# A norm's second sum of squares by a product with the squared weight, and two matmul tiles taken in turns by pairs of k

### What does this kernel compute?

```python
x = x + jnp.einsum('bsf,fd->bsd', u, w_ff2[l])      # first block, called x2 below
return rms_norm(x, norm_final)
...
h = modulate(rms_norm_2(x, norm1_w[l]), shift1, scale1)   # second block
proj = jnp.einsum('btd,de->bte', h, w_in[l])
...
def rms_norm(x, g):
    y = xf * lax.rsqrt(jnp.mean(xf * xf, axis=-1, keepdims=True) + EPS)
    return (y * g.astype(jnp.float32)).astype(x.dtype)
```

### What was edited?

x2 is no longer multiplied by `norm_final` ahead of the transposes. The weight is multiplied into the column gain that is applied behind them, in each bank of transposed activations. ScalarE squares x2 bank by bank into PSUM; VectorE multiplies these squares by the squared weight and sums them in the same instruction. The squared weight is computed once, early in the feed-forward layer. The transposes are ordered by bank of k, not by half of the tokens. Seven extra matmuls (`keep_warm`) ahead of the feature tiles go. The two first feature tiles, there and ahead of the query projection, are multiplied in turns, two values of k of one and then two of the other.

```diff
-            for tt in range(TT):
-                act.wait_ge(S("x2_done"), 2 * tt + 2)
-                sums(xres[:, tt, :], tt, D, over_xg, s_(SS["fin"]), S("squares"))
-                for b in (2 * tt, 2 * tt + 1):
-                    act.wait_ge(S("x2_weighted"), b + 1)
-                    nc.scalar.activation(over_z[:, b * 512:(b + 1) * 512], bank[b][:, :], ACT.Square,
-                                         accum_out=in2_sq[:, b:b + 1]).then_inc(S("in2_sq"), 1)
+            for b in range(4):
+                act.wait_ge(S("x2_done"), b + 1)
+                nc.scalar.activation(bank[b][:, :], xres[:, b // 2, (b % 2) * 512:(b % 2 + 1) * 512], ACT.Square,
+                                     accum_out=fin_parts[:, b:b + 1]).then_inc(S("fin_sq"), 1)
...
-            for tt in range(TT):
-                for b in range(4):
+            for b in range(4):
+                name, n = acc_freed("in2_T", b)
+                pe.wait_ge(S(name), n)
+                for tt in range(TT):
                     pe.wait_ge(S("in2_right" if b >= 2 else "in2_left"), tt + 1)
...
             ada_row(8)
-            keep_warm(7, bank[3][:, :])
-            for n in range(2):
-                f_tile_wide((T_IN2_F + n) % R, T_IN2_F + n + 1, bank[2 + n][:, :], None if n else "in2")
+            two_wide(T_IN2_F, 2, "in2")
...
+            def two_wide(base, at, turned):
+                for k in range(0, KC, 2):
+                    for n in range(2):
+                        f_tile_wide((base + n) % R, base + n + 1, bank[at + n][:, :], turned, range(k, k + 2))
...
-            for n in range(2):
-                f_tile_wide((T_WQ + n) % R, T_WQ + n + 1, bank[4 + n][:, :], None if n else "wq")
+            two_wide(T_WQ, 4, "wq")
...
+                if i == 1:
+                    v.wait_ge(S("consts1_in"), 64)
+                    own(ttt(fin_w2, tmp, tmp, ALU.mult)); own.sync()
...
+            def both_part(b):
+
+                v.wait_ge(S("fin_sq"), b + 1)
+                stt(bank[b][:, :], bank[b][:, :], 1.0, fin_w2[:, (b % 2) * 512:(b % 2 + 1) * 512], ALU.mult, ALU.mult,
+                    accum_out=in2_sq[:, b:b + 1]).then_inc(S("in2_sq"), 1)
+                v.wait_ge(S("in2_sq"), b + 1)
+                part = both_parts[:, b:b + 1]
+                own(stt(part, fin_parts[:, b:b + 1], EPS, in2_sq[:, b:b + 1], ALU.mult, ALU.add)); own.sync()
+                if b % 2 == 0:
+                    own(tsc(part, part, 1.0 / D, EPS * EPS, ALU.mult, ALU.add))
+                else:
+                    stt(rs("n1", b // 2), part, 1.0 / D, both_parts[:, b - 1:b], ALU.mult, ALU.add)\
+                        .then_inc(S("both_sq"), 1)
...
             x2_add(0)
-            x2_weigh(0)
             x2_add(1)
-            both_squares(0)
-            x2_weigh(1)
+            both_part(0)
+            x2_add(2)
+            both_part(1)
+            x2_add(3)
+            both_part(2)
             left_half(0)
-            both_squares(1)
+            both_part(3)
```

More of the change, by code:

```diff
@@ L72, in acc_freed @@
     if group == "in2_T":
-        return (("in2_left", 1), ("in2_right", 1), ("x2_weighted", 4), ("x2_weighted", 4))[bank]
+        return (("in2_sq", 1), ("in2_sq", 2), ("ffn_lo", N_FFN), ("ffn_lo", N_FFN))[bank]
     if last == "merged_T":
@@ L92 @@
 for _name, _n in [("mix", 8), ("mlp", 8), ("n1", 8), ("n2", 8), ("ygain", 8), ("bada", 32), ("c", 8),
-                  ("convw", 8), ("convb", 2), ("ba", 2), ("bx", 2), ("lam", 2), ("balpha", 4), ("sgb", 8)]:
+                  ("convw", 8), ("convb", 2), ("ba", 2), ("bx", 2), ("lam", 2), ("balpha", 4), ("sgb", 8), ("nfin", 8)]:
     COLS[_name] = (_at, _at + _n)
@@ L118 @@
 TURNS = ["mix", "y", "mlp", "in2", "merged", "wq"]
-SQUARES = ["mix", "lru", "att", "mlp", "fin", "sgv", "wq"]
+SQUARES = ["mix", "lru", "att", "mlp", "sgv", "wq"]
 ROOTS = ["mix", "hg", "lru", "att", "in20", "in21", "fin", "sgv", "gla", "wq0", "wq1",
@@ L334, in build @@
         in2_sq = st[:, 40:44]
+        fin_parts, both_parts = st[:, 16:20], st[:, 12:16]
+        fin_w2 = xg.rearrange("p a b -> p (a b)")[:, 0:D]
         SS = dict(mix=0, lru=1, att=2, mlp=3, fin=4, n1=5, sgm=6, sgv=7, n2=8, last=9, sgs=10, out=10)
@@ L513, in _ @@
                 nc.gpsimd.tensor_tensor(rs("n1", tt), rs("n1", tt), neghalf[:, 0:1], ALU.pow).then_inc(S("roots"), 1)
-            root(S("squares"), squared("fin"), s_(SS["fin"]), rs("fin"), 1.0 / D)
+            root(S("fin_sum"), 1, s_(SS["fin"]), rs("fin"), 1.0 / D)
             pool.wait_ge(S("in2_left"), 2)
@@ L773, in _ @@
             units(T_FFN, N_FFN)
-            over_xg = xg.rearrange("p a b -> p (a b)").rearrange("p (a d) -> p a d", a=TT)
-            over_z = zF.rearrange("p a b -> p (a b)")
+            for b in range(4):
+                act.wait_ge(S("x2_done"), b + 1)
+                nc.scalar.activation(bank[b][:, :], xres[:, b // 2, (b % 2) * 512:(b % 2 + 1) * 512], ACT.Square,
+                                     accum_out=fin_parts[:, b:b + 1]).then_inc(S("fin_sq"), 1)
             for tt in range(TT):
-                act.wait_ge(S("x2_done"), 2 * tt + 2)
-                sums(xres[:, tt, :], tt, D, over_xg, s_(SS["fin"]), S("squares"))
-                for b in (2 * tt, 2 * tt + 1):
-                    act.wait_ge(S("x2_weighted"), b + 1)
-                    nc.scalar.activation(over_z[:, b * 512:(b + 1) * 512], bank[b][:, :], ACT.Square,
-                                         accum_out=in2_sq[:, b:b + 1]).then_inc(S("in2_sq"), 1)
-            for tt in range(TT):
-                act.wait_ge(S("in2_sq"), 2 * tt + 2)
                 act.wait_ge(S("roots"), rooted(f"in2{tt}"))
-                nc.scalar.activation(xn[:, tt, 512:1024], bank[2 * tt + 1][:, :], ACT.Copy, scale=rs("n1", tt))\
+                nc.scalar.activation(xn[:, tt, 512:1024], xres[:, tt, 512:1024], ACT.Copy, scale=rs("n1", tt))\
                     .then_inc(S("in2_right"), 1)
@@ L1011, in first_two, with f_tile_wide @@
                             between(n - base)
-            def f_tile_wide(slot, count, dst, turned=None):
+            def f_tile_wide(slot, count, dst, turned=None, ks=range(KC)):
                 pe.wait_ge(lo_done, count)
-                for k in range(KC):
+                for k in ks:
                     if turned and k % 2 == 0:
@@ L1401, in _ @@
                 ada_columns(g, 64)
-            for tt in range(TT):
-                for b in range(4):
+            for b in range(4):
+                name, n = acc_freed("in2_T", b)
+                pe.wait_ge(S(name), n)
+                for tt in range(TT):
                     pe.wait_ge(S("in2_right" if b >= 2 else "in2_left"), tt + 1)
-                    if tt == 0:
-                        name, n = acc_freed("in2_T", b)
-                        pe.wait_ge(S(name), n)
                     for j in range(2):
@@ L1411, in _ @@
                                                    xn[:, tt, k * P:(k + 1) * P], ident[:, :])
-                    if tt:
-                        last.then_inc(acc_ready, 1)
+                last.then_inc(acc_ready, 1)
             ada_row(8)
-            keep_warm(7, bank[3][:, :])
-            for n in range(2):
-                f_tile_wide((T_IN2_F + n) % R, T_IN2_F + n + 1, bank[2 + n][:, :], None if n else "in2")
+            two_wide(T_IN2_F, 2, "in2")
             for n in range(2, N_IN2_F):
@@ L1719, in _ @@
             stt(tiny[:, 0:2], c_("lam"), -1.0, c_("lam"), ALU.mult, ALU.max).then_inc(S("lam_abs"), 1)
+            own(ttt(c_("n1"), c_("n1"), c_("nfin"), ALU.mult))
             v.wait_ge(S("mix_row"), 1)
@@ new lines, in x2_add @@
+            def x2_add(b):
+                filled("ffn", b, T_IN2_F)
+                stt(x_half(b), bank[b][:, :], rs("mlp", b // 2), x_half(b), ALU.mult, ALU.add).then_inc(S("x2_done"), 1)
+            def both_part(b):
[10 more added lines that the diff above has]
+                        .then_inc(S("both_sq"), 1)
@@ L2016, in left_half @@
             def left_half(tt):
                 v.wait_ge(S("roots"), rooted(f"in2{tt}"))
-                tsc(xn[:, tt, 0:512], bank[2 * tt][:, :], rs("n1", tt), None, ALU.mult).then_inc(S("in2_left"), 1)
+                tsc(xn[:, tt, 0:512], xres[:, tt, 0:512], rs("n1", tt), None, ALU.mult).then_inc(S("in2_left"), 1)
             x2_add(0)
-            x2_weigh(0)
             x2_add(1)
-            both_squares(0)
-            x2_weigh(1)
+            both_part(0)
+            x2_add(2)
+            both_part(1)
@@ L2025, in _ @@
+            x2_add(3)
+            both_part(2)
             left_half(0)
-            both_squares(1)
+            both_part(3)
+            parts = fin_parts.rearrange("p (a b) -> p a b", b=2)
+            ttt(s_(SS["fin"]).unsqueeze(2), parts[:, :, 0:1], parts[:, :, 1:2], ALU.add).then_inc(S("fin_sum"), 1)
             left_half(1)
@@ L2478 @@
         columns(a["lru_ba"][0]), columns(a["lru_bx"][0]), columns(a["lru_lambda"][0]), columns(a["b_alpha_2"][0]),
```

(2 more changed lines are left out.)

### What does the profiler show before the change?

One profiled execution on the slowest core, in us unless ns is written; L12 is line 12 of the kernel. 1 busy time (PEld: TensorE's weight loads), 2 busy tenths in 40 slices (PEclk: granted clock), 3 DMA queues, 4 the chain that ended last, 5 costly groups with the idle time before them and its releaser, 6 DMA issues.

```text
span 1354.1 us, 27266 instructions
## 1 busy us (share of the span) xinstructions
PE 1339.2 (99%) x9107; PEld 1171.5 (87%) x9107; DVE 768.4 (57%) x1627; ACT 714.8 (53%) x1147; POOL 1053.3 (78%) x466
## 2 busy tenths in 40 slices
PE   9999999999999999999999999999999999999997
PEld 8798999998788887899999988888888888888886
DVE  5765333336327534299970588888887878411113
ACT  7455655555375455345556544444455555556654
POOL 6665788886888867868888777777777777788885
PEclk9999999999999999999999999999999999999999
DMA  7555677773657544745555554455554555565552
GB/s 296 200 182 187 241 278 282 281 259 126 240 194 272 200 156 148 249 143 183 180 180 182 176 167 170 156 169 170 169 168 162 169 170 165 199 227 197 188 196 98
DMA packets 73137, 263.26 MB, mean 194 GB/s; under 512 B 8224, under 2 KB 9120, under 8 KB 72704
## 3 DMA queue, kind: packets, MB, share of 16 engines
q1 hardware_dynamic: 73088, 262.62, 56.3%
HBM read 259.97 MB, written 2.62 MB: 194 GB/s over the span
## 4 chain that ended last, share of the span: by engine, by line
PE 91%; POOL 2%; issue 2%; DVE 2%; ACT 1%; DMA 1%; SPq 0%; POOLq 0%; ACTq 0%; DVEq 0%
PE bank L1041 16%; PE bank L1043 15%; PE bank L1042 15%; PE bank L1022 10%; PE bank L999 7%; PE bank L1001 7%; PE bank L1000 7%; PE bank L1023 5%; PE bank L1564 3%; POOL wlo L473 2%; PE bank L1026 1%; PE bank L1025 1%; PE bank L1185 1%; DMA raw<-stream 1%; PE bank L1546 1%
## 5 line engine op out<-in xcount | busy, mean ns | idle before, releaser
L473 POOL TENSOR_TENSOR wlo<-raw,whi 128x1024 fp32r<-128x1024 f32 x432 | 1038.7, 2417 | 273.9 <-ACT whi L551 272.5
L551 ACT ACTIVATE whi<-raw 128x1024 fp32r<-128x1024 f32 x432 | 456.0, 1057 | 318.2 <-PE bank L1043 253.9
L1041 PE MATMUL bank<-whi,xhl 128*128 128x512 f32 x792 | 314.1, 397 | 1.0 <-POOL wlo L473 0.4
L1043 PE MATMUL bank<-whi,xhl 128*128 128x512 f32 x792 | 308.9, 390 | 0.0
L1042 PE MATMUL bank<-wlo,xhl 128*128 128x512 f32 x792 | 308.2, 389 | 0.0
L999 PE MATMUL bank<-xhl,whi 128*128 128x256 f32 x896 | 255.1, 285 | 0.9 <-DVE xhl L1650 0.7
L1000 PE MATMUL bank<-xhl,whi 128*128 128x256 f32 x896 | 253.5, 283 | 0.0
L1001 PE MATMUL bank<-xhl,wlo 128*128 128x256 f32 x896 | 253.4, 283 | 0.0
L1022 PE MATMUL bank<-xhl,whi 128*128 128x512 f32 x616 | 222.1, 399 | 1.0 <-DVE xhl L1645 1.0
L1041 PEld LDWEIGHTS bank<-whi,xhl 128*128 128x128 f32 x792 | 148.7, 188 | 33.1 <-DVE xhl L1896 1.1
L1043 PEld LDWEIGHTS bank<-whi,xhl 128*128 128x128 f32 x792 | 148.6, 188 | 31.9
(11 more groups left out here) (332 smaller groups left out, 1496.5 us busy)
## 6 DMA issues: line engine op xcount, KB each, us to landing
raw<-stream SPq DMA_DIRECT2D x432, 512.0 KB, 3.3
arena<-ada SPq DMA_DIRECT2D x48, 512.0 KB, 4.4
arena<-rows SPq DMA_DIRECT2D x5, 512.0 KB, 7.5
xs<-x SPq DMA_DIRECT2D x2, 512.0 KB, 6.8
arena<-rows SPq DMA_DIRECT2D x1, 1024.0 KB, 6.7
x_spill<-xs SPq DMA_DIRECT2D x1, 1024.0 KB, 6.5
xs<-x_spill SPq DMA_DIRECT2D x1, 1024.0 KB, 6.8
arena<-hgmask SPq DMA_DIRECT2D x1, 512.0 KB, 7.4
```

What stands on the lines that cost most here:

```text
L473: nc.gpsimd.tensor_tensor(wlo[:, slot, :], raw[:, slot, :], whi[:, slot, :].bitcast(F32), ALU.subtract).then_inc(lo_done, 1)
L551: nc.scalar.activation(whi[:, slot, :], raw[:, slot, :], ACT.Copy).then_inc(hi_done, 1)
L1041: nc.tensor.matmul(bank[b][:, :], ah[:, ts], whi[:, slot, cs], start=start, stop=False)
L1043: last = nc.tensor.matmul(bank[b][:, :], al[:, ts], whi[:, slot, cs], start=False, stop=final)
```

### How fast was the old version?

| | before |
|---|---|
| median of 3 executions | 1354.79 us (1354.57 to 1355.46) |
| profiled execution, span | 1354.1 us |
| TensorE matmul busy | 1339.2 us (99%) |
| GpSimd busy | 1053.3 us (78%) |
| VectorE busy | 768.4 us (57%) |
| ScalarE busy | 714.8 us (53%) |
| chain that ended last | TensorE 91%, GpSimd 2%, issue 2%, VectorE 2% |
| granted TensorE clock | 1.00 in 300 to 364 us and 520 to 545 us |

### Did it help?

New time over old: 1.0026, so close to no change.

The changed kernel takes 1358.21 us (median of 8 executions, 1357.76 to 1359.32) against 1354.84 us of the kernel before measured beside it (8 executions, 1353.33 to 1355.46). The ratio is 1.0026, 95% interval 1.0016 to 1.0036: slower by about 3.4 us. The profiled execution took 1357.79 us, with a span of 1356.0 us.

A forecast was written before the change was run, and what follows sets the result against it. With TensorE busy 99% of the span, only its waits between groups were taken to count. Norm 1.5, transposes 0.3 and delayed load 1.4, less 0.5 for the query projection's stall, gave 2.7 us slower: 1357.5 us, range 1355.2 to 1360.2.

The forecast's parts named there:

- The norm's chain on VectorE: End of the feed-forward layer: sums, adds and first left half run one after the other, last left half 1.5 us later.
- The transposes: Behind the norm: the second bank's transposes no longer have their first half done ahead, 0.3 us more.
- The clock: Near 325 us: without the seven extra matmuls TensorE idles longer; a lower clock would add some 2 us, outside the sum.
- The turns delay the load behind the constants: First feature tile: finished 1.4 us later in turns, delaying the residual pass, the constants and the next tile's load by 1.4 us.
- TensorE's own saving of 0.5 us: At the feature tiles: TensorE saves 0.5 us, but the wait for the load behind the constants hides it.
- The stall in the query projection: Ahead of the query projection: the turns fill a stall of about 0.5 us, counted as a gain.

### Why was the prediction right in its total and wrong in two steps?

The kernel was predicted at 1357.5 us and took 1358.21 us against 1354.84 us. The main cause of the loss is the longer norm at the end of the feed-forward layer, and behind it the lower TensorE clock in the gap that it leaves. Measured from the start of the last feed-forward matmul, the first feature tile of the second block starts at 14.47 us instead of 10.64 us, 3.8 us later. With VectorE's last two adds alone put ahead of its weighted sums, the stretch from that mark to the tile behind the feature tiles fell from 38.35 to 35.97 us, the most of any single edit; with the small operations and the clock mended too it fell to 35.01 us. The kernel before has 35.10 us, of which 0.57 us are a wait of TensorE for a load that landed later than in any other trace.

**The norm's chain on VectorE.** The step was: ScalarE's squares of x2 can't begin earlier than before, and four sums, the adds and a half one after the other end 1.5 us later. The mechanism was right, the size short: the last left half ended 2.28 us later. The adds account for 1.31 us, which came back when they were put first. The missing 0.8 us was one small operation between the sums, a scalar_tensor_tensor of 128x1 that took 1.01 us instead of 0.16 us. Its two operands are both tensors in SBUF, and it ended together with GpSimd's running subtraction of a weight tile. Written as tensor_scalar it took 0.21 us beside the same subtraction. The Trainium skill, "GPSIMD Engine Reference", section 1, Specifications, says that GpSimd shares its SBUF interfaces with VectorE and contends with VectorE instructions that have two SBUF inputs; these traces agree, 1.01 against 0.21 us.

**The transposes.** The step was: their first half is no longer done ahead, 0.3 us. From the end of the last left half to ScalarE's first work behind the transposes it is 328.05 - 326.36 = 1.69 us against 0.81 us before; with filler matmuls that kept the clock at 1.00 it was 1.03 us. So the order costs 0.2 us, near what was predicted, and the rest is the clock.

**The clock.** The step was: without the seven extra matmuls TensorE idles longer near 325 us, and a lower clock would add some 2 us. It was told as a risk and left out of the sum, and that was wrong. TensorE was busy 1.00 us of the 4 us ahead of 326 us, the granted clock fell from 1.00 to 0.50, the 1.2 GHz level, and stood there to 332 us. With fourteen filler matmuls in the gaps, and VectorE's chain unchanged, the first tile started 1.4 us earlier. Hence 2.3 us for VectorE, 0.2 us for the order and 1.4 us for the clock make 3.9 us, against 3.8 us measured. The prediction tied the clock to the seven matmuls that the change took out. They stood behind the transposes, and the clock had begun to fall in 324 to 326 us, ahead of that place; the gap lay ahead of it too and came from the longer chain and the transposes held back. Whether the seven would have brought the clock back sooner is open, as no run put them back alone. The Trainium skill, "TensorE: Matmul & The Clock Gate", section "What's actually happening", says that the default state is throttled and that activity releases it. The traces agree: 0.50 behind the gap, and 1.00 with fillers in it.

**The turns delay the load behind the constants.** The step was: the first tile ends 1.4 us later in turns, VectorE's second residual pass waits for it, and the constants and the next tile's load wait for that, 1.4 us. This step failed. The first tile did end 1.6 us later in turns. (The prediction counts four k steps of the other tile; it is six, 2.1 us, less the stall of 0.5 us.) But the turns alone, in the kernel before, left the time where it was (ratio 1.0002). The first tile's later release also keeps GpSimd from its next subtraction, so the pass ran in 1.27 us instead of 2.79 us and ended 17.67 us behind the mark, against 17.60 us before. I had carried its old duration over although its neighbour had moved. In the whole change the pass ends 4.0 us later, at 21.64 us behind the mark, and even then TensorE does not wait for the load: the weights are ready at 36.9 us and TensorE comes to them at 38.35 us. The wait of 0.57 us before, which was to hide TensorE's own saving of 0.5 us, is gone as well. Its load took 10.30 us from issue to rounding, against 8.14 us in the changed kernel and 8.40 us with the turns alone. Whether that is more than the spread between executions is open.

**The stall in the query projection.** The step was: the turns fill 0.5 us there. They fill it, but the third tile then waits for VectorE to read the first (TensorE idle 0.20 us before it), and a gain of 0.2 us is left from the feature tiles' end to the end of the kernel.

The misses cancelled: 1.4 us of a delay that did not come, and 0.6 us of a wait that was gone, stand against 1.4 us of clock and 0.8 us of the held operation that were not in the sum. That the total came near was luck.

What stays open: all seven other traces lie 0.3 to 1.5 us nearer to the one trace of the kernel before than their times do. The late load in that trace accounts for 0.57 us of it. A second trace of that kernel would tell how often the load lands so late; none was taken.

### What carries over to other kernels?

When a chain on one engine is rewritten, put the work that needs nothing new ahead of the first wait: two adds of 0.7 us were free in VectorE's 2.3 us of idle time and cost 1.3 us behind it. A gap on TensorE that grows (here to 3.4 us in two parts, with two transposes between them) can have a second price behind its length, in this case 1.4 us of the lower clock, and it belongs into the sum, not among the risks. Where a VectorE operation on two tensors in SBUF moves relative to GpSimd's work, its duration can move too, so it can't be taken from the old trace: the same residual pass took 2.79 or 1.27 us. And where a conclusion rests on one trace of the kernel before, look for a wait in it that no other trace has: 0.57 us for a late load made three mended causes look like the whole loss, when 0.6 us of it were left.

### What did the runs show of the hardware?

A VectorE scalar_tensor_tensor of 128x1 with both tensors in SBUF took 1.01 us when it met a GpSimd subtraction and ended within 0.02 us of it; the five others of its form in the same kernel took 0.16 us, and the tensor_scalar with a scalar from memory 0.21 us, met or not. It works both ways: GpSimd's subtraction of 128x1024 that began 0.27 us behind a residual pass of 1.28 us took 3.27 us, where it mostly takes 2.4 us. In the kernel before, the second residual pass began 1.70 us ahead of the end of a subtraction and took 2.79 us, where it takes 1.27 us alone. In the changed kernel the clock at its low level lasted from about 325 to 332 us; with TensorE's gap shorter by 1.3 us (VectorE's last two adds put ahead of its sums) only one of the three stretches of 2 us behind the gap stood at 0.50 in full.
